# Activations of the wide products: high and low half of a depth block side by side in one tensor, chunk by chunk

## The chip, the cores and the metric

The kernel runs on one core of a Trainium2 chip. The metric is the device time of one execution in microseconds, median of several runs.

## The reference

One inference step of a one-layer hybrid decoder for two request groups that share their weights: a prompt of 1024 tokens and a sample group of 8 × 4 tokens, 1056 tokens together. Model width 1024, all in float32:

```python
q, kc, vc, ks, vs, kw, vw, gn, u, v, ga, gb = mixer_inputs(rms_norm(x, g_mix), w_in, pos)
o_a = nsa_prompt(...)            # or nsa_sample(...): sparse attention, three branches
x = x + merge_branches(o_a, gmlp_spatial(u, v, ...), ga, gb, w_a, w_b, w_out)
x = x + cross_attend(rms_norm(x, g_cross), mk, mv, w_cq, w_co)
x = x + swiglu(rms_norm(x, g_ffn), w_gate, w_up, w_down)    # hidden width 2816
y = rms_norm(x, g_final)
```

The kernel also returns new cache rows and memory keys and values. What matters here are the wide products, those of all 1056 tokens with `w_in`, the two branch matrices, `w_out`, `w_cq`, `w_co`, `w_gate`, `w_up` and `w_down`.

## The kernel before

Activations lie feature-major: feature block k (128 features) on the partitions, tokens along the free dimension. T = 1056 tokens are cut into CH = 3 chunks of C = 352, so that one chunk's product fits one bank of 512 floats. The model width gives KD = 8 depth blocks.

A product runs in reduced-precision float32 with both operands split in a rounded high half and the rest. `SplitStream` streams the weights: SyncE loads a tile of 128 output columns (line 126), ScalarE (or GpSimd in the first product) rounds it into `w_hi` (lines 140 and 144), GpSimd subtracts to make `w_lo` (line 152), with two slots each. `SplitStream.terms` (lines 185 to 194) then issues, for each depth block, three matmuls into the same bank: `hi·w_hi` (line 191), `lo·w_hi` (192) and `hi·w_lo` (193). Each has 352 moving columns and loads its own 128×128 weights first. `multiply_tile` (line 196) does this for the three chunks of an output tile, and `multiply` loops over pairs of tiles. `multiply_pair` (line 209) starts the first product: it takes two tiles chunk by chunk, so its groups go c0, c0, c1, c1, c2, c2.

The activations' halves are made before each product: `Parts.round` (ScalarE, lines 410 to 416) writes `hi`, `Parts.rest` (VectorE, lines 418 to 425) writes `lo`, one call per chunk, eight operations each. In the first product the same stands inside `project` (lines 767 and 844). There are these pairs: `mix_hi`, `mix_lo` (product with `w_in`), `mid_hi`, `mid_lo` (branches, `w_out`, `w_cq`), `tail_hi`, `tail_lo` (`w_co`, `w_gate`, `w_up`), each `[128, 8, 1056]`; and `a_hi`, `a_lo`, `[128, 4, 1056]`, the hidden activations of the feed-forward part. `sb` places a tensor at the left end of the on-chip memory, `sb_right` at the right end, each behind the last one placed.

`feed_forward` (line 2227) goes through the 22 hidden blocks in groups of four (the last has two): gate and up tiles of the group, whose results VectorE joins to `up` and splits into `a_hi` and `a_lo` (lines 2390 and 2392), then the down product of the group, added into `xT` (line 2403). The last group's down product is cut in other chunks, 512, 384 and 160 tokens (`LAST`), interleaved with the final norm. TensorE executes in the order written: a group's gate and up products are issued behind the down product of the group before. VectorE's writes into `a` wait for the gate product of their own group (`st.done`).

Of the kernel before, what the change touches and what calls it, by code (L numbers as in the profile page):

```python
# [7 lines left out]
ALU = mybir.AluOpType  # L8
# [6 lines left out]
P = 128  # L15
# [244 lines left out]
def products(ps, hi, lo, depth=KD):  # L260

    return lambda b, c: [(ps[b][:, 0:C], 0, [(hi[:, k, cols(c)], lo[:, k, cols(c)]) for k in range(depth)])]

# [5 lines left out]
def cols(c):  # L269
    return slice(c * C, c * C + C)  # L270
# [132 lines left out]
class Parts:  # L403
# [6 lines left out]
    def round(self, act, c):  # L410
        for k in range(KD):
            hi, x = self.hi[:, k, cols(c)], self.src[k][:, cols(c)]
            if self.gain is None:
                act.copy(hi, x).then_inc(self.rounded, 1)
            else:
                act.mul(hi, x, self.gain[:, k:k + 1]).then_inc(self.rounded, 1)

    def rest(self, dve, c):
        for k in range(KD):
            hi, lo, x = self.hi[:, k, cols(c)].bitcast(F32), self.lo[:, k, cols(c)], self.src[k][:, cols(c)]  # L420
            dve.wait_ge(self.rounded, KD * c + k + 1)
            if self.gain is None:
                dve.tensor_tensor(lo, x, hi, ALU.subtract).then_inc(self.split, 1)  # L423
            else:
                dve.scalar_tensor_tensor(lo, x, self.gain[:, k:k + 1], hi, ALU.mult, ALU.subtract).then_inc(self.split, 1)
# [67 lines left out]
def build(nc, i, o):  # L493
    with ExitStack() as top, nc.allow_non_contiguous_dma(reason="small tables"):
# [12 lines left out]
        def sb(ctx, name, shape, dt=F32):  # L507
            return ctx.enter_context(nc.sbuf_tensor(name, shape, dt))
# [17 lines left out]
        def halved(ctx, name):  # L526

            return sb(ctx, f"{name}_hi", [P, KD, T], F32R), sb(ctx, f"{name}_lo", [P, KD, T], F32R)

        with ExitStack() as mid:  # L530
# [3 lines left out]
            with ExitStack() as mix:  # L534
# [30 lines left out]
                with ExitStack() as att:  # L565
# [10 lines left out]
                    st.place_halves(sb_right, wide, "mid", KD, (1,))  # L576
                    hi, lo = (sb_right(wide, f"mid_{x}", [P, KD, T], F32R) for x in ("hi", "lo"))
                    to_out = Parts(sem, "out", [qk[:, k] for k in range(KD)], hi, lo)
# [23 lines left out]
            st.place_halves(sb_right, tail, "tail", KD, (1,))  # L602
            hi, lo = (sb_right(tail, f"tail_{x}", [P, KD, T], F32R) for x in ("hi", "lo"))
            late = LateNorm(sem, "ffn", xT, hi, lo, gains[:, G_FFN], ones, eps, flat(qk[:, 8:10, :]), sb_right(tail, "ffn_sq", [P, C])[:])
# [6 lines left out]
def project(nc, i, sem, sb, banks, xT, x_kept, hi, lo, qk, uv, gr, gate_kept, ident, ones, eps, gains, g, mem):  # L611
# [5 lines left out]
    with ExitStack() as ctx:  # L617
# [32 lines left out]
        with nc.Block() as block:  # L650
# [86 lines left out]
            def _(act):  # L737
# [19 lines left out]
                for c in range(CH):  # L757
                    for t in range(3 * c, 3 * c + 3):
                        take_rows(act, act.copy, 0, t)
                    if c == 0:  # L760
                        act.wait_ge(gain_set, 1)
                    if c == 2:
                        square_rows(0)
                    for h in range(2):
                        act.wait_ge(taken[h], 3 * c + 3)
                    for k in range(KD):
                        act.mul(hi[:, k, cols(c)], xT[:, k, cols(c)], gains[:, g, k:k + 1]).then_inc(rounded, 1)
                square_rows(1)
# [34 lines left out]
            def _(dve):  # L803
# [28 lines left out]
                for c in range(CH):  # L832
# [9 lines left out]
                    for k in range(KD):  # L842
                        dve.wait_ge(rounded, KD * c + k + 1)
                        dve.scalar_tensor_tensor(lo[:, k, cols(c)], xT[:, k, cols(c)], gains[:, g, k:k + 1],
                                                 hi[:, k, cols(c)].bitcast(F32), ALU.mult, ALU.subtract).then_inc(split, 1)
                keep_roots(0)
# [1177 lines left out]
def merge(nc, i, sem, sb, banks, st, oT, uv, qk, hi, lo, gate_kept, ahead):  # L2024
# [3 lines left out]
    with ExitStack() as ctx:  # L2028
# [8 lines left out]
        with nc.Block() as block:  # L2037
# [18 lines left out]
            @block.tensor  # L2056
            def _(pe):
                groups = lambda b, c: [
                    (ps[2 * b + m][:, 0:C], 4 * m, [(hi[:, 4 * m + k, cols(c)], lo[:, 4 * m + k, cols(c)]) for k in range(4)]) for m in range(2)]
                for m in range(2):  # L2060
                    st.multiply_tile(pe, 0, 0, m, groups, by_k=parts.split if m == 0 else None)
                st.multiply(pe, 2, KD - 2, groups)
# [164 lines left out]
def feed_forward(nc, i, o, sem, sb, st, m0, late, xT, qk, ident, eps):  # L2227
# [5 lines left out]
    with ExitStack() as ctx:  # L2233
        a_hi, a_lo = (sb(ctx, f"a_{x}", [P, FF_DEPTH, T], F32R) for x in ("hi", "lo"))
        gate, up = (qk[:, n, :].rearrange("p (c t) -> p c t", c=CH) for n in range(2))
# [22 lines left out]
        last_at, last_f, last_size = plan[-1][1:]  # L2258
        last_q = CH * last_at

        with nc.Block() as block:
# [35 lines left out]
            def _(pe):  # L2297
# [19 lines left out]
                for q in range(KD * CH):  # L2317
# [5 lines left out]
                    pe.wait_ge(st.freed, st.sets + last_q + max(q - 3, 0))  # L2323
                    st.terms(pe, n // 4, [(ps[q % 4][:, 0:t1 - t0], last_size * (n % 4), [(a_hi[:, k, t0:t1], a_lo[:, k, t0:t1]) for k in range(last_size)])])
                    if q in TURN_AFTER:
# [40 lines left out]
            def _(dve):  # L2366
# [4 lines left out]
                def hidden(it, n, f, first):  # L2371
# [8 lines left out]
                    for c in range(CH):  # L2380
                        q, p = 3 * first + CH + c, 9 * (f + n + 1) + 3 * c
                        to_hi, to_lo = (flat(x[:, bass.ds(it + n, 1), cols(c)]) for x in (a_hi, a_lo))
                        dve.wait_ge(st.done, 6 * it + (q + 7))
# [405 lines left out]
```

## Time and profile before

| | |
|---|---|
| median of 3 runs | 2215.38 us (2214.71 to 2215.53) |
| span of the profiled execution | 2214.8 us |
| TensorE busy | 2118.7 us (96%) |
| VectorE, ScalarE, GpSimd busy | 929.5, 551.1, 611.8 us |
| DMA | 175.77 MB, mean 79 GB/s |

The profile is of one execution. The span goes from its first to its last instruction. A matmul's recorded length (0.32 us for 352 columns) overlaps with its neighbours', so a busy TensorE is not one at its peak: how fast it goes is seen from the distance of starts. PEld are the weight loads, DVE is VectorE, ACT ScalarE, POOL GpSimd. In the table by stretch the clock is the granted TensorE clock as a share of 2.4 GHz.

### The profile page before, as it was taken

What the parts mean: (1) busy time and instruction counts of PE and PEld (TensorE: products, weight loads), DVE (VectorE), ACT (ScalarE), POOL (GpSimd) and SP (SyncE); (2) the same over time, 40 slices, a digit from 0 to 9 for tenths busy, and PEclk for the clock granted to TensorE, in tenths of its full rate; (3) what the DMA queues carried; (4) which work ended last, traced back from release to release, by engine and by line L of the source; (5) the groups of instructions that cost most, each with busy time, mean ns of one, the idle gap of its engine ahead of it and who ended that gap; (6) DMA issues with size and microseconds to landing.
All of it is one profiled execution on the core that took longest, in us unless ns stands there. A gap on an engine that the chain in (4) does not pass through costs nothing. (4 is left out here: it accounts for less than half of the span.)

```text
span 2214.8 us, 38450 instructions
## 1 busy us (share of the span) xinstructions
PE 2118.7 (96%) x14076; PEld 1962.7 (89%) x14076; DVE 929.5 (42%) x1958; ACT 551.1 (25%) x1151; POOL 611.8 (28%) x531
## 2 busy tenths in 40 slices
PE   7999999988989999799999988999999999999998
PEld 6999999965855767599999878999999999999997
DVE  4111111186336676455661346563333333333335
ACT  5002211122326655222030332221111111111112
POOL 2233322245224444412212322212212122121220
PEclk9999999999979999899999999999999999999999
DMA  6212222394323000544212432110211112111121
GB/s 199 55 47 62 72 90 93 127 262 151 90 62 136 1 2 1 142 146 146 85 39 67 191 120 62 46 49 29 67 31 55 48 33 62 33 53 48 33 62 78
DMA packets 206648, 175.77 MB, mean 79 GB/s; under 512 B 25867, under 2 KB 186348, under 8 KB 205963
## 3 DMA queue, kind: packets, MB, share of 16 engines
q1 hardware_dynamic: 197450, 152.96, 22.7%
q10 hardware_dynamic: 4448, 11.81, 1.5%
q0 software_dynamic: 4640, 9.61, 1.5%
q8 instruction: 61, 1.00, 0.2%
q14 instruction: 49, 0.39, 0.1%
HBM read 147.02 MB, written 27.39 MB: 79 GB/s over the span
## 5 line engine op out<-in xcount | busy, mean ns | idle before, releaser
L152 POOL TENSOR_TENSOR tail_w_lo<-mem_last_slot,tail_w_hi 128x1024 fp32r<-128x1024 f32 (+1 forms) x94 | 183.3, 1950 | 689.8 <-ACT tail_w_hi L140 689.8
L191 PE MATMUL ff_psum<-tail_hi,tail_w_hi 128*128 128x352 f32 x1056 | 341.2, 323 | 1.0 <-PEq L2112 1.0
L192 PE MATMUL ff_psum<-tail_lo,tail_w_hi 128*128 128x352 f32 x1056 | 338.5, 321 | 0.0
L193 PE MATMUL ff_psum<-tail_hi,tail_w_lo 128*128 128x352 f32 x1056 | 338.2, 320 | 0.0
L191 PE MATMUL bank<-mix_hi,in_w_hi 128*128 128x352 f32 x840 | 271.9, 324 | 1.3 <-issue 1.3
L192 PE MATMUL bank<-mix_lo,in_w_hi 128*128 128x352 f32 x840 | 270.0, 321 | 0.0
L193 PE MATMUL bank<-mix_hi,in_w_lo 128*128 128x352 f32 x840 | 269.9, 321 | 0.0
L140 ACT CAST tail_w_hi<-mem_last_slot 128x1024 fp32r<-128x1024 f32 (+1 forms) x94 | 81.2, 863 | 509.3 <-PE ff_psum L193 433.4
L191 PEld LDWEIGHTS ff_psum<-tail_hi,tail_w_hi 128*128 128x128 f32 x1056 | 198.1, 188 | 2.0 <-issue 1.5
L192 PEld LDWEIGHTS ff_psum<-tail_lo,tail_w_hi 128*128 128x128 f32 x1056 | 198.4, 188 | 0.1
L193 PEld LDWEIGHTS ff_psum<-tail_hi,tail_w_lo 128*128 128x128 f32 x1056 | 197.9, 187 | 0.0
L191 PE MATMUL bank<-mid_hi,mid_w_hi 128*128 128x352 f32 x576 | 187.3, 325 | 6.9 <-DVE mid_lo L423 3.6
L192 PE MATMUL bank<-mid_lo,mid_w_hi 128*128 128x352 f32 x576 | 185.2, 322 | 0.0
L193 PE MATMUL bank<-mid_hi,mid_w_lo 128*128 128x352 f32 x576 | 185.2, 321 | 0.0
L191 PE MATMUL ff_psum<-a_hi,tail_w_hi 128*128 128x352 f32 (+3 forms) x528 | 171.1, 324 | 0.8 <-DVE qk L2385 0.8
L192 PE MATMUL ff_psum<-a_lo,tail_w_hi 128*128 128x352 f32 (+3 forms) x528 | 171.0, 324 | 0.0
L193 PE MATMUL ff_psum<-a_hi,tail_w_lo 128*128 128x352 f32 (+3 forms) x528 | 170.9, 324 | 0.0
L191 PEld LDWEIGHTS bank<-mix_hi,in_w_hi 128*128 128x128 f32 x840 | 158.1, 188 | 1.7 <-issue 1.6
L192 PEld LDWEIGHTS bank<-mix_lo,in_w_hi 128*128 128x128 f32 x840 | 158.4, 189 | 0.0
L193 PEld LDWEIGHTS bank<-mix_hi,in_w_lo 128*128 128x128 f32 x840 | 158.0, 188 | 0.0
L2403 DVE TENSOR_TENSOR xT<-xT,ff_psum 128x352 f32 x120 | 62.6, 521 | 155.4 <-PE ff_psum L193 155.4
L152 POOL TENSOR_TENSOR mid_w_lo<-mid_raw,mid_w_hi 128x1024 fp32r<-128x1024 f32 x24 | 59.9, 2495 | 208.2 <-ACT mid_w_hi L140 208.2
(394 smaller groups left out, 3822.2 us busy)
## 6 DMA issues: line engine op xcount, KB each, us to landing
in_raw<-w_in SPq DMA_DIRECT2D x70, 256.0 KB, 3.2
mem_last_slot<-w_gate SPq DMA_DIRECT2D x44, 256.0 KB, 3.2
mem_last_slot<-w_up SPq DMA_DIRECT2D x44, 256.0 KB, 3.3
mem_last_slot<-w_down SPq DMA_DIRECT2D x80, 128.0 KB, 2.2
gate_kept<-x_first ACTq DMA_DIRECT2D x16, 528.0 KB, 2.7
uv<-gate_kept SPq DMA_DIRECT2D x16, 528.0 KB, 4.6
mem_ring<-cache_mem_v SPq DMA_DIRECT2D x8, 1024.0 KB, 13.2
mem_ring<-cache_mem_k SPq DMA_DIRECT2D x7, 1024.0 KB, 7.0
```

Of the source, the lines that this page charges most:

```text
L140: eng.copy(self.w_hi[m % 2][:, 0:depth], self.raw[:, m % 2, 0:depth]).then_inc(self.rounded, 1)
L152: pool.tensor_tensor(lo, raw, hi.bitcast(F32), ALU.subtract).then_inc(self.split, 1)
L191: pe.matmul(out, hi, x_hi, start=k == 0, stop=False)
L192: pe.matmul(out, hi, x_lo, start=False, stop=False)
L193: last = pe.matmul(out, lo, x_hi, start=False, stop=k == len(terms) - 1)
L2403: return dve.tensor_tensor(x, x, ps[b][:, 0:C], ALU.add)
```

## The change

The two halves of a product's activations become views of one tensor. Its elements are ordered chunk, depth block, half, token: behind the 352 high values of a block's chunk lie its 352 low values, then the next block's. All accesses change from `hi[:, k, cols(c)]` to `hi[:, c, k]`. In the feed-forward part `a_hi` and `a_lo` do the same with depth 4, except for the last group, whose chunks are cut otherwise: `last_hi` and `last_lo` see the same memory as two halves, each block by block with 1056 tokens in a row. No instruction is added or taken away.

```diff
 def products(ps, hi, lo, depth=KD):
 
-    return lambda b, c: [(ps[b][:, 0:C], 0, [(hi[:, k, cols(c)], lo[:, k, cols(c)]) for k in range(depth)])]
+    return lambda b, c: [(ps[b][:, 0:C], 0, [(hi[:, c, k], lo[:, c, k]) for k in range(depth)])]
+
+
+def side_by_side(sb, ctx, name, depth):
+
+    n = 2 * CH * depth * C
+    both = sb(ctx, f"{name}_hi_lo", [P, n], F32R)[:, 0:n].rearrange("p (c k h t) -> p c k h t", c=CH, k=depth, h=2)
+    return both[:, :, :, 0], both[:, :, :, 1]
...
     def round(self, act, c):
         for k in range(KD):
-            hi, x = self.hi[:, k, cols(c)], self.src[k][:, cols(c)]
+            hi, x = self.hi[:, c, k], self.src[k][:, cols(c)]
...
     def rest(self, dve, c):
         for k in range(KD):
-            hi, lo, x = self.hi[:, k, cols(c)].bitcast(F32), self.lo[:, k, cols(c)], self.src[k][:, cols(c)]
+            hi, lo, x = self.hi[:, c, k].bitcast(F32), self.lo[:, c, k], self.src[k][:, cols(c)]
...
-                    hi, lo = (sb_right(wide, f"mid_{x}", [P, KD, T], F32R) for x in ("hi", "lo"))
+                    hi, lo = side_by_side(sb_right, wide, "mid", KD)
...
-            hi, lo = (sb_right(tail, f"tail_{x}", [P, KD, T], F32R) for x in ("hi", "lo"))
+            hi, lo = side_by_side(sb_right, tail, "tail", KD)
...
-        a_hi, a_lo = (sb(ctx, f"a_{x}", [P, FF_DEPTH, T], F32R) for x in ("hi", "lo"))
+        n = 2 * FF_DEPTH * T
+        a = sb(ctx, "a_hi_lo", [P, n], F32R)[:, 0:n]
+        a_hi, a_lo = (a.rearrange("p (c k h t) -> p c k h t", c=CH, k=FF_DEPTH, h=2)[:, :, :, h] for h in range(2))
+        a = a.rearrange("p (h x) -> p h x", h=2)
...
+        last_hi, last_lo = (a[:, h].rearrange("p (k t) -> p k t", t=T)[:, 0:last_size] for h in range(2))
...
-                    st.terms(pe, n // 4, [(ps[q % 4][:, 0:t1 - t0], last_size * (n % 4), [(a_hi[:, k, t0:t1], a_lo[:, k, t0:t1]) for k in range(last_size)])])
+                    st.terms(pe, n // 4, [(ps[q % 4][:, 0:t1 - t0], last_size * (n % 4), [(last_hi[:, k, t0:t1], last_lo[:, k, t0:t1]) for k in range(last_size)])])
...
-                        to_hi, to_lo = (flat(x[:, bass.ds(it + n, 1), cols(c)]) for x in (a_hi, a_lo))
+                        if f == last_f:
+                            to_hi, to_lo = (flat(x[:, bass.ds(it + n, 1), cols(c)]) for x in (last_hi, last_lo))
+                        else:
+                            to_hi, to_lo = (flat(x[:, c, bass.ds(it + n, 1)]) for x in (a_hi, a_lo))
```

The same edit is made where the first product writes its halves, in `halved` (`mix`), and in the groups of `merge`.

## Rows read from the trace of the kernel before

**Rows 1.** The page's head and its busy times by engine

```profile
span 2214.8 us, 38450 instructions
...
PE 2118.7 (96%) x14076; PEld 1962.7 (89%) x14076; DVE 929.5 (42%) x1958; ACT 551.1 (25%) x1151; POOL 611.8 (28%) x531
```

**Rows 2.** The page's chain that ended last, by engine, share of the span

```profile
PE 35%; DVE 0%; ACT 0%; issue 0%; DVEq 0%
```

**Rows 3.** Table by stretch: length, busy us (count) of PE, PEld, DVE, ACT, POOL, clock, DMA

```profile
1667.20:2172.40 505.20, 505.20 (x3170) 505.13 (x3168) 176.34 (x306) 69.06 (x102) 110.77 (x60) 1.00 0.16 47
```

**Rows 4.** Groups by form on PE: first term of each wide product

```profile
L191 PE MATMUL ff_psum<-tail_hi,tail_w_hi 128*128 128x352 f32 x1056 | 341.2, 323 | 1.0 <-PEq L2112 1.0
...
L191 PE MATMUL bank<-mix_hi,in_w_hi 128*128 128x352 f32 x840 | 271.9, 324 | 1.3 <-issue 1.3
...
L191 PE MATMUL bank<-mid_hi,mid_w_hi 128*128 128x352 f32 x576 | 187.3, 325 | 6.9 <-DVE mid_lo L423 3.6 <-DVEq L230 2.2 <-PEq L2112 1.0
...
L191 PE MATMUL ff_psum<-a_hi,tail_w_hi 128*128 128x352 f32 x480 | 154.6, 322 | 0.0
...
L191 PE MATMUL bank<-tail_hi,tail_w_hi 128*128 128x352 f32 x192 | 62.1, 323 | 3.8 <-DVE tail_lo L423 3.8
```

**Rows 5.** Timeline of PE, 1575 to 1714 us: start, length (us); starts of three products

```profile
1575.68 0.33 PE L191 MATMUL ff_psum<-tail_hi,tail_w_hi 128*128 128x352 f32 x1
...
1667.26 0.32 PE L191 MATMUL ff_psum<-a_hi,tail_w_hi 128*128 128x352 f32 x1
...
1713.43 0.33 PE L191 MATMUL ff_psum<-tail_hi,tail_w_hi 128*128 128x352 f32 x1
```

**Rows 6.** Timeline of PE, 36.9 to 38.4 us: first terms of k = 0 to 3, chunk 1

```profile
36.91 0.33 PE L191 MATMUL bank<-mix_hi,in_w_hi 128*128 128x352 f32 x1
...
37.41 0.32 PE L191 MATMUL bank<-mix_hi,in_w_hi 128*128 128x352 f32 x1
...
37.88 0.33 PE L191 MATMUL bank<-mix_hi,in_w_hi 128*128 128x352 f32 x1
...
38.38 0.32 PE L191 MATMUL bank<-mix_hi,in_w_hi 128*128 128x352 f32 x1
```

**Rows 7.** Timeline of PE, 55.1 to 56.6 us: first terms of k = 1 to 4, chunk 0

```profile
55.14 0.32 PE L191 MATMUL bank<-mix_hi,in_w_hi 128*128 128x352 f32 x1
...
55.63 0.32 PE L191 MATMUL bank<-mix_hi,in_w_hi 128*128 128x352 f32 x1
...
56.10 0.33 PE L191 MATMUL bank<-mix_hi,in_w_hi 128*128 128x352 f32 x1
...
56.59 0.32 PE L191 MATMUL bank<-mix_hi,in_w_hi 128*128 128x352 f32 x1
```

**Rows 8.** Timeline of PE, 58.5 to 70.1 us: first matmul of four groups in a row

```profile
58.53 0.33 PE L191 MATMUL bank<-mix_hi,in_w_hi 128*128 128x352 f32 x1
...
62.41 0.32 PE L191 MATMUL bank<-mix_hi,in_w_hi 128*128 128x352 f32 x1
...
66.25 0.32 PE L191 MATMUL bank<-mix_hi,in_w_hi 128*128 128x352 f32 x1
...
70.09 0.32 PE L191 MATMUL bank<-mix_hi,in_w_hi 128*128 128x352 f32 x1
```

**Rows 9.** Groups by form on DVE: writers of the halves

```profile
L2390 DVE CAST a_hi<-qk 128x352 f32 x63 | 59.2, 940 | 9.9 <-DVE qk L2388 1.8
...
L2392 DVE TENSOR_TENSOR a_lo<-qk,a_hi 128x352 f32 x63 | 33.1, 526 | 7.8 <-DVE a_hi L2390 0.2
...
L423 DVE TENSOR_TENSOR tail_lo<-qk,tail_hi 128x352 fp32r<-128x352 f32 x24 | 12.6, 597 | 1.7 <-ACT tail_hi L414 1.7
```

**Rows 10.** Waits of PE: us in total, times, longest us

```profile
PE bank L191 <- DVE tail_lo L423: 3.8, 2, 2.0
PE bank L191 <- DVE mid_lo L423: 3.6, 2, 2.9
```

More of the change, by code:

```diff
@@ L526, in halved @@
         def halved(ctx, name):
-            return sb(ctx, f"{name}_hi", [P, KD, T], F32R), sb(ctx, f"{name}_lo", [P, KD, T], F32R)
+            return side_by_side(sb, ctx, name, KD)
         with ExitStack() as mid:
@@ L766, in _ @@
                     for k in range(KD):
-                        act.mul(hi[:, k, cols(c)], xT[:, k, cols(c)], gains[:, g, k:k + 1]).then_inc(rounded, 1)
+                        act.mul(hi[:, c, k], xT[:, k, cols(c)], gains[:, g, k:k + 1]).then_inc(rounded, 1)
                 square_rows(1)
@@ L843, in _ @@
                         dve.wait_ge(rounded, KD * c + k + 1)
-                        dve.scalar_tensor_tensor(lo[:, k, cols(c)], xT[:, k, cols(c)], gains[:, g, k:k + 1],
-                                                 hi[:, k, cols(c)].bitcast(F32), ALU.mult, ALU.subtract).then_inc(split, 1)
+                        dve.scalar_tensor_tensor(lo[:, c, k], xT[:, k, cols(c)], gains[:, g, k:k + 1],
+                                                 hi[:, c, k].bitcast(F32), ALU.mult, ALU.subtract).then_inc(split, 1)
                 keep_roots(0)
@@ L2058, in _ @@
                 groups = lambda b, c: [
-                    (ps[2 * b + m][:, 0:C], 4 * m, [(hi[:, 4 * m + k, cols(c)], lo[:, 4 * m + k, cols(c)]) for k in range(4)]) for m in range(2)]
+                    (ps[2 * b + m][:, 0:C], 4 * m, [(hi[:, c, 4 * m + k], lo[:, c, 4 * m + k]) for k in range(4)]) for m in range(2)]
                 for m in range(2):
```

## The prediction

> **What bounds the kernel now.** I read the page's busy times first: TensorE is busy for 2118.7 of 2214.8 us [rows 1]. The chain of waits ends in the products of the feed-forward part, PE 35% and every other engine 0% [rows 2]. Then the table by stretch: from 1667.2 to 2172.4 us PE is busy for all 505.20 us at a granted clock of 1.00, that is at the 2.4 GHz level, with DVE at 176.34 and ACT at 69.06 us [rows 3]. There is nothing to hide behind and no gap to close; time changes here only if the step from one matmul to the next changes. The list of groups by form gives their number [rows 4]: a product is three terms (`hi·w_hi`, `lo·w_hi`, `hi·w_lo`, lines 191 to 193), so the depth-8 products have 3 × (840 + 576 + 192 + 1056) = 7992 matmuls of 352 columns, and the chunked down products 3 × 480 = 1440. The "mean ns" of those rows (322 to 325) is not the step, since matmuls overlap; the step comes from starts in the timeline. A gate/up block starts at 1575.68 and its 576 matmuls end where the down product starts, at 1667.26: 91.58 us / 576 = 158.99 ns. The 288 of the down product run to 1713.43: 46.17 / 288 = 160.3 ns [rows 5]. So 7992 × 0.159 + 1440 × 0.1603 = 1501 us of the span are these steps. 352 columns at 2.4 GHz are 146.7 ns, so 12.3 ns of each step (13.6 in the down product) are something else. One nanosecond on the depth-8 step is 8.0 us.
>
> **What the change takes away and adds.** No instruction: the same matmuls, roundings and subtractions, waits and DMAs in the same order on the same queues. Both halves together still take 67,584 bytes of a partition (33,792 for `a`), so no other tensor moves. Each operand is still 352 contiguous values. What differs is where each operand starts. Count in units of one chunk row, 352 × 4 = 1408 bytes. Before, `hi` of block k, chunk c starts at unit 3k + c, and `lo` 24 units further (12 in `a`), an even number: the three matmuls of one k all read an even unit or all an odd one, and the next k is the other kind. After, `hi` starts at unit 2(8c + k), always even, and `lo` at the unit behind it, always odd: every k reads even, odd, even. In `a`, 2(4c + k) does the same.
>
> **Does the step depend on that?** The trace has a place that answers in part. After a gap the step is slower for some groups, and there the triples of one group alternate. Chunk 1 (36.91 us): starts of the first term at 36.91, 37.41, 37.88, 38.38, so triples of 0.50, 0.47, 0.50 us; k = 0 and 2, odd units, are slow [rows 6]. Chunk 0 (from k = 1): 55.14, 55.63, 56.10, 56.59, so 0.49, 0.47, 0.49; again the odd units (k = 1, 3) are slow, though now k is odd [rows 7]. It goes with 3k + c, not with k, and the weights know nothing of c. So where the moving operand starts does enter the step, by some 20 ns in a triple at this place.
>
> The Trainium skill, "SBUF — State Buffer", section "Who interferes with whom", says that "PE and ACT never wait on anyone" and gives TensorE two independent read ports, one for the moving operand and one for weights. By that rule no address matters and the change is worth exactly 0; all the chance would go to "within 0.2%". Rows 6 and 7 speak against it here, with 0.47 against 0.50 us for the same work.
>
> The same "after a gap" passage also shows that the pace is not set by addresses alone: groups start at 58.53, 62.41, 66.25, 70.09, that is 3.88, 3.84 and 3.84 us for 24 matmuls (161.7 and 160.0 ns), before it settles at the 158.99 above, with one layout throughout [rows 8, 5]. And the down product, whose `a` lies at another distance from its weights (left end against right end of the memory; `mix` and `mid` lie a whole number of 256 bytes from theirs, by the sizes of the tensors between), stays at 160.3 [rows 5]; it also waits more often, each 12 matmuls instead of 24, so that it may be either.
>
> **The sum.** (1) The passages after a gap: the odd triples cost 0.495, the even ones 0.475 (means of rows 6 and 7). If a matmul costs by its own unit, a triple goes from (0.495 + 0.475) / 2 = 0.485 to (2 × 0.475 + 0.495) / 3 = 0.482 us, 3 ns less; eight such groups of 8 triples in the program, an estimate (a few at the start of each product on fresh activations), make 64 × 3 ns = 0.2 us. (2) The settled step of the 7992: in 10 ns of resolution its triples don't differ, and even-odd-even occurs nowhere in the trace, so its price has to be bounded. Upwards, the nearest row is the next slower pace that this instruction shows at full clock for long, 160.3 ns: +1.32 × 7992 = +10.5 us. The far end is the pace after a gap held throughout, 161.7: +2.7 × 7992 = +21.6 us. Downwards nothing excludes a gain: no row is below 158.99, so I take the same 1.32 ns the other way, -10.5 us; the far end is all that lies over 146.7 ns, 12.3 × 7992 + 13.6 × 1440 = 118 us. I take 0, the settled pace itself [rows 5] being the nearest row: the same instruction reads the same two kinds of unit, and only their order differs. (3) The down product: same reasoning, +-1.3 × 1440 = +-1.9 us, taken as 0. Its last part (512, 384 and 160 columns) is unchanged, because `last_hi` and `last_lo` start where `a_hi` and `a_lo` started before. (4) DVE and ACT write and read the halves at new places: 63 and 3 casts and subtractions into `a` and 24 a stage in `tail` [rows 9]. Cost 0 on the path in the settled stages: DVE idles for 505 - 176 = 329 us of that stretch [rows 3]. If the cover is gone, as at the start of a product, PE waits for `lo` for 3.8 and 3.6 us in all [rows 10]; 10% on those operations would be under 0.8 us. The offsets that DVE computes in its loops change their multiplier (1056 to 704), not their number that I can see; bound 0 to 0.1 us for each of 22 passes, hidden likewise. (5) The last group writes `a` in another form over what the earlier down product read; the write already waits for a matmul issued behind that product, so no wait is added.
>
> Sum: -0.2 us on the profiled span of 2214.8, 2214.6. The runs' median of 2215.38 is 0.6 us over the span, so 2215.2 us. About 0.2%, 4.4 us, is what a measurement of this kernel can tell from no change; that is 0.55 ns on the depth-8 step.
>
> **Rivals.** *Slower: the new order breaks the rhythm.* Before, the kind of unit changes at one step in three; after, at two in three. If a change of kind is what costs, or if the settled pace is a rhythm of six matmuls (even triple, odd triple) that even-odd-even can't keep, the 7992 go to the pace of the down product: 2215.4 + 10.5 = 2225.9 us. It decides from +0.55 ns a step. For it: the pace does slip by 1 to 2.7 ns with one and the same code [rows 8]. Against it: 158.99 holds over 576 matmuls across changes of chunk and tile, where the order of units is broken as well [rows 5].
>
> *Faster: the high half always starts on the better kind of unit.* Two of three matmuls read `hi`. If even is the cheap kind in the settled pace as it is in rows 6 and 7, or if a low half straight behind its high half shortens the hand-over in those 12.3 ns, the step falls; by the mirrored bound to 157.7 ns, 2215.4 - 10.5 = 2204.9 us. Against it: before, half of all triples are even throughout, and in the settled stretch I can't see that they are quicker.
>
> *It does nothing at all:* reads are served at one rate wherever they start, and rows 6 and 7 are a matter of how the queue fills after a gap. Then 2215.4 us. It shares a bound with the forecast.
>
> **How the numbers follow.** Forecast with the last rival (within 0.2%: 2211.0 to 2219.8) 0.42; faster 0.32; slower 0.26. The signed cases hold more than half, so the forecast's own range is 2211 to 2220. For 8 in 10 it reaches into both: down to 2202 (-13, the mirrored bound on the 7992 and the 1440 and a little) and up to 2227 (+12.4, the pace of the down product and as much on that product itself). What is left out, a tenth on each side, is a step above 160.5 or below 157.4 ns.
>
> **What would show it.** Instruction counts, DMA rows and DVE, ACT and POOL busy times stay as they are. The step: starts of a gate/up block and of its down product, again over 576 and 288 matmuls; 159.0 +- 0.5 means the forecast, 160.3 the slower rival, 157.7 the faster. In the passage after a gap the alternation of 0.47 and 0.50 has to vanish, all triples being alike; if it stays, the kind of unit was not its cause. The prediction is wrong if the settled step moves by over 0.55 ns, or if PE shows new idle time before a product, which would be (4) or (5).

## The result and the profile after

The changed kernel takes 2227.25 us (median of 5 runs, 2225.61 to 2232.96) against 2215.53 us (2214.71 to 2218.56) for the kernel before on the same chip: ratio 1.0052, 95% interval 1.0038 to 1.0065. It is slower by 11.7 us. Timed again later (six runs, below) it is slower by 6.7 us, ratio 1.0030, 1.0017 to 1.0043.

The head of the page after, its busy times and the share of the chain that ended last, against [rows 1, 2]:

```profile
span 2231.3 us, 38450 instructions
...
PE 2131.8 (96%) x14076; PEld 1977.5 (89%) x14076; DVE 929.1 (42%) x1958; ACT 551.4 (25%) x1151; POOL 611.3 (27%) x531
...
PE 34%; DVE 0%; ACT 0%; issue 0%; DVEq 0%
```

Same number of instructions, same counts on each engine, VectorE, ScalarE and GpSimd within 0.5 us of before. Only PE and PEld are busier, by 13.1 and 14.8 us, and the chain is PE's as before. The table by stretch, for a stretch of the feed-forward part as long as the one of [rows 3] (columns as there):

```profile
1681.90:2187.10 505.20, 505.20 (x3159) 505.20 (x3158) 175.89 (x306) 69.09 (x102) 110.82 (x60) 1.00 0.16 47
```

PE is busy for all of it at clock 1.00, as before, but starts 3159 matmuls in 505.20 us instead of 3170: 0.35% fewer. There is no idle time to explain; the step is longer. The timeline of PE, starts of a gate/up block, of its down product and of the next block, against [rows 5]:

```profile
1589.77 0.33 PE L191 MATMUL ff_psum<-tail_hi_lo,tail_w_hi 128*128 128x352 f32 x1
...
1681.93 0.32 PE L191 MATMUL ff_psum<-a_hi_lo,tail_w_hi 128*128 128x352 f32 x1
...
1728.02 0.33 PE L191 MATMUL ff_psum<-tail_hi_lo,tail_w_hi 128*128 128x352 f32 x1
```

92.16 us / 576 = 160.00 ns (158.99 before), and 46.09 / 288 = 160.03 ns (160.3 before). The same 160.00 is found over 504 matmuls in a row of the first product and of a middle one. So, with 160.00 against 158.99 in all products of depth 8, 1.01 x 7992 - 0.27 x 1440 = +7.7 us come from the step.

The passage after the first gap in the first product, first terms of one group, against [rows 6, 7], and the first matmuls of four groups in a row after the next gap, against [rows 8]:

```profile
38.25 0.32 PE L191 MATMUL bank<-mix_hi_lo,in_w_hi 128*128 128x352 f32 x1
...
38.73 0.33 PE L191 MATMUL bank<-mix_hi_lo,in_w_hi 128*128 128x352 f32 x1
...
39.21 0.32 PE L191 MATMUL bank<-mix_hi_lo,in_w_hi 128*128 128x352 f32 x1
...
39.69 0.33 PE L191 MATMUL bank<-mix_hi_lo,in_w_hi 128*128 128x352 f32 x1
...
40.17 0.32 PE L191 MATMUL bank<-mix_hi_lo,in_w_hi 128*128 128x352 f32 x1
```

```profile
59.77 0.33 PE L191 MATMUL bank<-mix_hi_lo,in_w_hi 128*128 128x352 f32 x1
...
63.62 0.33 PE L191 MATMUL bank<-mix_hi_lo,in_w_hi 128*128 128x352 f32 x1
...
67.45 0.33 PE L191 MATMUL bank<-mix_hi_lo,in_w_hi 128*128 128x352 f32 x1
...
71.30 0.33 PE L191 MATMUL bank<-mix_hi_lo,in_w_hi 128*128 128x352 f32 x1
```

Four triples of 0.48 us each: the alternation of 0.47 and 0.50 is gone. And groups of 3.85, 3.83 and 3.85 us follow: the pace is at 160 ns at once and stays there, where before it went from 161.7 over 160.0 to 158.99.

The writers of the halves on VectorE, groups by form, against [rows 9], and PE's waits for them, against [rows 10]:

```profile
L2404 DVE CAST a_hi_lo<-qk 128x352 f32 x63 | 59.3, 941 | 9.8 <-DVE qk L2402 1.8
...
L2406 DVE TENSOR_TENSOR a_hi_lo<-qk,a_hi_lo 128x352 f32 x63 | 33.1, 526 | 9.2 <-DVE a_hi_lo L2404 0.2
...
L430 DVE TENSOR_TENSOR tail_hi_lo<-qk,tail_hi_lo 128x352 fp32r<-128x352 f32 x24 | 12.6, 597 | 1.7 <-ACT tail_hi_lo L421 1.7
```

```profile
PE bank L191 <- DVE tail_hi_lo L430: 3.7, 2, 2.0
...
PE bank L191 <- DVE mid_hi_lo L430: 2.9, 1, 2.9
```

941, 526 and 597 ns, within 1 ns of before, and waits of 3.7 and 2.9 us instead of 3.8 and 3.6. These rows show nothing new off PE.

The steps leave 4 us of the 11.7 us open. The lengths of the stretches in the profiled runs, each from its first matmul to the first one of what follows (us; "repeat" is the second timing's profile, "last" the kernel at the end of this document):

```
                           before   after  repeat    last
first product (mix)         411.6   415.1   412.2   409.6
attention between           513.2   519.8   517.9   513.5
branches, w_out, w_cq       284.8   288.0   287.6   286.7
cross-attention between     108.5   108.3   108.2   109.2
w_co and first gate/up      189.3   190.4   190.4   189.0
the feed-forward part       677.4   679.7   679.7   673.3
```

The attention stretch has none of the changed matmuls. Over the kernels of this document it lies anywhere from 511.5 to 519.8 us, with a mean granted clock of 0.93 to 0.95 in it; the shortest, 511.5, belongs to a kernel that is the change moved by 128 bytes. The four kernels in which that clock was lowest (0.934 to 0.938, both profiles of the change among them) have the four longest stretches, 517.8 to 519.8 us; the other ten, at 0.940 to 0.950, take 511.5 to 515.9 us. So I take its 6.6 us for scatter of the clock, which these rows fit and no run isolates; the changed kernel's profiled run, 2232.96 us, is also the slowest of its five. That the median of those five runs holds 4 us more than the steps explain, and the repeat 1 us less, was not settled further.

### The profile page after: what moved, and what is told of

It reads as the page before. It is cut to its first block and busy times, and to the rows that moved or that the text cites. A ratio compares the mean times of both kernels' runs of the same rounds, so it can differ in the third digit from the quotient of the medians.

```text
span 2231.3 us, 38450 instructions
## 1 busy us (share of the span) xinstructions
PE 2131.8 (96%) x14076; PEld 1977.5 (89%) x14076; DVE 929.1 (42%) x1958; ACT 551.4 (25%) x1151; POOL 611.3 (27%) x531
## 5 line engine op out<-in xcount | busy, mean ns | idle before, releaser
L191 PE MATMUL ff_psum<-tail_hi_lo,tail_w_hi 128*128 128x352 f32 x1056 | 343.2, 325 | 1.0 <-PEq L2119 1.0
L192 PE MATMUL ff_psum<-tail_hi_lo,tail_w_hi 128*128 128x352 f32 x1056 | 339.0, 321 | 0.0
L193 PE MATMUL ff_psum<-tail_hi_lo,tail_w_lo 128*128 128x352 f32 x1056 | 338.0, 320 | 0.0
L191 PE MATMUL bank<-mix_hi_lo,in_w_hi 128*128 128x352 f32 x840 | 274.2, 326 | 1.5 <-issue 1.5
L192 PE MATMUL bank<-mix_hi_lo,in_w_hi 128*128 128x352 f32 x840 | 270.8, 322 | 0.0
L193 PE MATMUL bank<-mix_hi_lo,in_w_lo 128*128 128x352 f32 x840 | 269.9, 321 | 0.0
L192 PEld LDWEIGHTS ff_psum<-tail_hi_lo,tail_w_hi 128*128 128x128 f32 x1056 | 200.4, 190 | 0.1
L191 PEld LDWEIGHTS ff_psum<-tail_hi_lo,tail_w_hi 128*128 128x128 f32 x1056 | 197.8, 187 | 2.0 <-issue 1.5
L193 PEld LDWEIGHTS ff_psum<-tail_hi_lo,tail_w_lo 128*128 128x128 f32 x1056 | 198.2, 188 | 0.0
L191 PE MATMUL bank<-mid_hi_lo,mid_w_hi 128*128 128x352 f32 x576 | 189.4, 329 | 6.2 <-DVE mid_hi_lo L430 2.9
L192 PE MATMUL bank<-mid_hi_lo,mid_w_hi 128*128 128x352 f32 x576 | 186.7, 324 | 0.0
L193 PE MATMUL bank<-mid_hi_lo,mid_w_lo 128*128 128x352 f32 x576 | 186.1, 323 | 0.0
L191 PE MATMUL ff_psum<-a_hi_lo,tail_w_hi 128*128 128x352 f32 (+3 forms) x528 | 171.6, 325 | 0.8 <-DVE qk L2399 0.8
L192 PE MATMUL ff_psum<-a_hi_lo,tail_w_hi 128*128 128x352 f32 (+3 forms) x528 | 170.4, 323 | 0.0
L192 PEld LDWEIGHTS bank<-mix_hi_lo,in_w_hi 128*128 128x128 f32 x840 | 160.6, 191 | 0.0
L191 PEld LDWEIGHTS bank<-mix_hi_lo,in_w_hi 128*128 128x128 f32 x840 | 158.3, 188 | 1.9 <-issue 1.8
```

What stands on the lines that cost most here:

```text
L191: pe.matmul(out, hi, x_hi, start=k == 0, stop=False)
L192: pe.matmul(out, hi, x_lo, start=False, stop=False)
L193: last = pe.matmul(out, lo, x_hi, start=False, stop=k == len(terms) - 1)
```

## The experiments

In what follows a row's **kind** is the distance of its start from the start of the weights, modulo 256 bytes: *even* is 0, *odd* is 128. A chunk row is 11 x 128 bytes, so the units of the prediction are these kinds. A block's three matmuls read hi, lo, hi. Before: all even or all odd, block by block in turn. After: even, odd, even in each block. In the down product of both kernels 64 bytes are added to these.

My theory: the pace of the stream follows the sequence of kinds. Rival one: it is the neighbourhood, a low half straight behind its high half, or the order chunk by chunk. Rival two: absolute addresses count. Since the products run one after the other without touching each other's data, one kernel can try four layouts. Below, a name stands for a pair and its products: mix (first product), mid (branches, `w_out`, `w_cq`), tail (`w_co`, gate and up), and a (down product). All were made with one class of views, in which `at` gives the place of the high row and `apart` the distance of its low row, in floats:

```diff
+class Rows:
+    def __init__(self, of, at):
+        self.of, self.at = of, at
+    def __getitem__(self, where):
+        _, c, k = where
+        at = self.at(c, k)
+        return self.of[:, at:at + C]
...
+    both = sb(ctx, f"{name}_hi_lo", [P, n], F32R)
+    return Rows(both, at), Rows(both, lambda c, k: at(c, k) + apart)
```

**Four layouts at once.** Mix has the order of the kernel before with `lo` 128 bytes further; mid has, chunk by chunk, eight high rows and then eight low rows; tail is the change with 128 bytes left free behind each high row; `a` is as before but 192 bytes further.

```diff
+    n, at, apart = {
+        "mix": (2 * depth * T + 64, lambda c, k: k * T + c * C, depth * T + 32),
+        "mid": (2 * CH * depth * C, lambda c, k: (2 * c * depth + k) * C, depth * C),
+        "tail": (CH * depth * (2 * C + 32), lambda c, k: (c * depth + k) * (2 * C + 32), C + 32),
+    }[name]
...
+        a = sb(ctx, "a_hi_lo", [P, 2 * FF_DEPTH * T + 64], F32R)[:, 48:48 + 2 * FF_DEPTH * T]
```

> Three products with three layouts, read by their settled step (distance of starts over whole products). Units of 128 bytes: a start is even or odd. Product with w_in (mix): layout of before, only the low half 128 bytes further, so that hi and lo of a block are of unlike kind, as after the change, while the order stays as before. Middle products (mid): chunk by chunk, but the 8 high blocks of a chunk first and then its 8 low ones, so hi and lo are of like kind and blocks alternate. Last products (tail): side by side as after, with 128 bytes of padding behind each high block, so that lo is of hi's kind and blocks alternate. Theory 'unlike kinds in one triple': 160.0 ns in mix, 159.0 in mid and tail. Rival 'closeness or chunk order': 159.0 in mix, 160.0 in tail, and in mid 160.0 if chunk order is the cause. Down product: layout of before, its start moved by 192 bytes so that it lies a multiple of 256 bytes from the weights like the other products: 159.0 instead of 160.3 if the distance to the weights matters, 160.3 if not. Whole time by the first theory: 2220, by the rival 2222 (before 2215.5).

The timeline of PE in this kernel: first terms 576 matmuls apart in mix, then a gate/up block, its down product and the next block:

```profile
76.22 0.33 PE L191 MATMUL bank<-mix_hi_lo,in_w_hi 128*128 128x352 f32 x1
...
169.34 0.33 PE L191 MATMUL bank<-mix_hi_lo,in_w_hi 128*128 128x352 f32 x1
...
1583.86 0.32 PE L191 MATMUL ff_psum<-tail_hi_lo,tail_w_hi 128*128 128x352 f32 x1
...
1675.38 0.32 PE L191 MATMUL ff_psum<-a_hi_lo,tail_w_hi 128*128 128x352 f32 x1
...
1721.20 0.32 PE L191 MATMUL ff_psum<-tail_hi_lo,tail_w_hi 128*128 128x352 f32 x1
```

Mix: 93.12 / 576 = 161.67 ns, with the order of before and the low half moved by 128 bytes. Tail: 91.52 / 576 = 158.89 ns, with high and low side by side and chunk by chunk as in the change and only the kinds set back. Down: 45.82 / 288 = 159.1 instead of 160.3 ns. Mid goes at 158.9 in `w_out` and `w_cq`, but at 161.1 in the branches, and so does the first gate/up block of tail, with the layout of the 158.89; two paces of one layout come up again below. So rival one falls: where blocks of one kind alternate, the pace of before is reached with high and low side by side and chunk by chunk too; where the kinds are mixed within a block, it is not, though order and neighbours are those of before.

**Moved by 64 bytes, and all of one kind.** Mix: the layout of before, 64 bytes further. Mid: rows of 1088 floats, so that chunks 0 and 2 are all even and chunk 1 all odd. Tail: all even. `a` as before.

```diff
+        "mix": (2 * depth * T + 64, lambda c, k: 16 + k * T + c * C, depth * T),
+        "mid": (2 * depth * (T + 32), lambda c, k: k * (T + 32) + c * C, depth * (T + 32)),
+        "tail": (CH * depth * 2 * (C + 32), lambda c, k: (c * depth + k) * 2 * (C + 32), C + 32),
```

> Mix: layout of before, everything moved by 64 bytes against the weights: 160.3 ns as in the down product of before if the distance to the weights matters, 159.0 if not. Mid: layout of before with rows of 1088 instead of 1056 floats, so that all blocks of a chunk, high and low, start on units of one kind: 159.0 by 'unlike kinds in one triple' (there is none), 160.0 if it is the alternation from block to block that keeps the faster step. Tail: side by side with 128 bytes of padding behind each half, all starts of one kind: 159.0 by the first theory, 160.0 by the alternation theory and by closeness. Down product: layout of before as control, 160.3 ns. Whole time 2216 to 2224.

First matmuls of four groups in a row in mid (chunks 0, 1, 2, 0), timeline of PE:

```profile
1002.40 0.32 PE L191 MATMUL bank<-mid_hi_lo,mid_w_hi 128*128 128x352 f32 x1
...
1006.24 0.32 PE L191 MATMUL bank<-mid_hi_lo,mid_w_hi 128*128 128x352 f32 x1
...
1010.04 0.32 PE L191 MATMUL bank<-mid_hi_lo,mid_w_hi 128*128 128x352 f32 x1
...
1013.88 0.32 PE L191 MATMUL bank<-mid_hi_lo,mid_w_hi 128*128 128x352 f32 x1
```

Even groups take 3.84 us (160.0 ns a matmul), the odd one 3.80 (158.3). Tail, all even, goes at 160.00; mix at 160.2, as the down product of before does, which has the same 64 bytes. So no change of kind at all (all even) is as slow as the change's two in three, and the down product's 160.3 was its place and not its waits.

**The change with its rows padded.** All four pairs as tail in the first experiment: blocks in turn even and odd again.

```diff
+        a = sb(ctx, "a_hi_lo", [P, CH * FF_DEPTH * (2 * C + 32)], F32R)
+        a_hi, a_lo = (a[:, 0:CH * FF_DEPTH * (2 * C + 32)].rearrange("p (c k x) -> p c k x", c=CH, k=FF_DEPTH)[:, :, :, h:h + C] for h in (0, C + 32))
```

> The change with 128 bytes of padding behind each high block in all four tensors, so that lo is of hi's kind and blocks alternate in kind as before; everything else as after. If unlike kinds in a triple are the cause: 159.0 ns in mix, mid and tail, some 160 in the down product, and the time of before, 2215.5 +- 3. If closeness or the chunk order is the cause: 160.0 ns everywhere and 2224 to 2227.

2223.03 us against 2218.33, ratio 1.0019 (1.0004 to 1.0035): not as fast as before, by 4.2 us. The timeline shows why; two gate/up blocks of the same kernel, each with the start of its down product:

```profile
1580.46 0.33 PE L191 MATMUL ff_psum<-tail_hi_lo,tail_w_hi 128*128 128x352 f32 x1
...
1673.27 0.32 PE L191 MATMUL ff_psum<-a_hi_lo,tail_w_hi 128*128 128x352 f32 x1
...
1719.36 0.33 PE L191 MATMUL ff_psum<-tail_hi_lo,tail_w_hi 128*128 128x352 f32 x1
...
1810.88 0.32 PE L191 MATMUL ff_psum<-a_hi_lo,tail_w_hi 128*128 128x352 f32 x1
```

92.81 / 576 = 161.13 ns in one block, 91.52 / 576 = 158.89 in the next, and so in turn, with one and the same layout and code. The product of `w_co` goes at 161.1 too; with 2.14 ns more on 504 of its matmuls and on 1440 of the gate/up blocks, and 0.5 us less in the down product, the steps add up to 3.7 us. There are two rhythms for this sequence, and either can hold for a whole product. In the kernel before, two of three changes of chunk repeat a kind, and there the pace went from 161.7 to 158.99 on its own [rows 8, 5]; here the turn of even and odd never breaks within a product. That the repeats are what ends the slower rhythm is a guess that no run tests.

**The change, 128 bytes further from the weights.** Odd, even, odd in each block, by moving the activations in mid, tail and `a`, and in mix by moving the weights (the gap of 32 floats).

```diff
+            sb(ctx, f"{name}_gap", [P, 32])
...
+        "mid": (2 * CH * depth * C + 64, lambda c, k: 32 + (c * depth + k) * 2 * C, C),
+        "tail": (2 * CH * depth * C + 64, lambda c, k: 32 + (c * depth + k) * 2 * C, C),
...
+        a = sb(ctx, "a_hi_lo", [P, n + 64], F32R)[:, 16:16 + n]
```

> The change as it is, moved by 128 bytes against its weights, so that the order of kinds is odd, even, odd instead of even, odd, even. In mix it is the weights that move (128 bytes left free ahead of them) and the activations stay; in mid, tail and the down product the activations move. If only the distance between activations and weights counts, mix, mid and tail show one and the same step; if the address itself counts, mix stays at 160.0 ns and differs from mid and tail. The step by 'each matmul pays by its own kind' (even 160.0, odd 158.3 as chunks 1 of the last run): (2 x 158.3 + 160.0) / 3 = 158.9, and the time of before, 2215 to 2218 on a chip like the last one; by 'unlike kinds in one triple are what costs': 160.0 or more, and 2224 or more.

2244.03 us (2240.58 to 2245.52) against 2215.92: ratio 1.0128 (1.0111 to 1.0145). The timeline, a block, its down product and the next (`terms` is a line lower in this file):

```profile
1589.02 0.33 PE L192 MATMUL ff_psum<-tail_hi_lo,tail_w_hi 128*128 128x352 f32 x1
...
1682.46 0.33 PE L192 MATMUL ff_psum<-a_hi_lo,tail_w_hi 128*128 128x352 f32 x1
...
1729.18 0.33 PE L192 MATMUL ff_psum<-tail_hi_lo,tail_w_hi 128*128 128x352 f32 x1
```

93.44 / 576 = 162.22 and 46.72 / 288 = 162.2 ns; mix, with its activations where the change has them and its weights moved, 93.44 / 576 = 162.22 as well. So it is the distance from the weights that counts, not the address: rival two falls. (162.22 - 158.99) x 7992 + 1.9 x 1440 = 28.5 us; measured 28.1. This is the firmest link between step and time: 128 bytes turn +0.5% into +1.3%.

**All of one kind, other offsets.** Mid all odd and tail all at 64 bytes; mix as before, 32 bytes further. Then, in a second kernel, mid all at 192 bytes, tail as mid of the first experiment, mix 96 bytes further, `a` all odd.

```diff
+        "mix": (2 * depth * T + 64, lambda c, k: 8 + k * T + c * C, depth * T),
+        "mid": (2 * CH * depth * 384 + 64, lambda c, k: (c * depth + k) * 768 + 32, 384),
+        "tail": (2 * CH * depth * 384 + 64, lambda c, k: (c * depth + k) * 768 + 16, 384),
```

> One look at other distances from the weights, each half-row padded to 1536 bytes so that all starts of a stage have one distance modulo 256. Mid: 128 bytes (all odd): 158.3 ns in all three chunks if the kind alone decides, as in chunk 1 of the run with even blocks; 159 to 160 if that was a matter of the chunk. Tail: 64 bytes: 159 to 161; no theory gives a number. Mix: layout of before moved by 32 bytes: between 159.0 (unmoved) and 160.2 (moved by 64) if the distance works smoothly. Down product as after the change: 160.05.

```diff
+        "mix": (2 * depth * T + 64, lambda c, k: 24 + k * T + c * C, depth * T),
+        "mid": (2 * CH * depth * 384 + 64, lambda c, k: (c * depth + k) * 768 + 48, 384),
+        "tail": (2 * CH * depth * C, lambda c, k: (2 * c * depth + k) * C, depth * C),
...
+        a_hi, a_lo = (a[:, 16:16 + CH * FF_DEPTH * 768].rearrange("p (c k h x) -> p c k h x", c=CH, k=FF_DEPTH, h=2)[:, :, :, h, 0:C] for h in range(2))
```

> Mid: all starts 192 bytes from the weights modulo 256; tail: planes (high blocks of a chunk, then its low ones), 158.9 ns as mid had with this layout; mix: layout of before moved by 96 bytes: 159 to 160.5. Down product: all starts odd, 128 bytes from the weights: 158.3 ns instead of 160.3 if the kind alone decides there too, which over 1440 matmuls is 2.9 us.

All odd was expected at 158.3. Mid of the first kernel, three groups in a row:

```profile
959.59 0.33 PE L191 MATMUL bank<-mid_hi_lo,mid_w_hi 128*128 128x352 f32 x1
...
963.59 0.33 PE L191 MATMUL bank<-mid_hi_lo,mid_w_hi 128*128 128x352 f32 x1
...
967.59 0.33 PE L191 MATMUL bank<-mid_hi_lo,mid_w_hi 128*128 128x352 f32 x1
```

4.00 us a group, 166.7 ns, all through the branches and again in `w_cq`: the slowest pace seen in these products at full clock. But `w_out`, between them in the same kernel, with its rows at the same places, goes at the fast pace; two of its groups in a row:

```profile
1074.65 0.32 PE L191 MATMUL bank<-mid_hi_lo,mid_w_hi 128*128 128x352 f32 x1
...
1078.45 0.32 PE L191 MATMUL bank<-mid_hi_lo,mid_w_hi 128*128 128x352 f32 x1
```

3.80 us, 158.3 ns, in 22 groups. Down product of the second kernel, its first matmul and that of the next block:

```profile
1683.26 0.32 PE L191 MATMUL ff_psum<-a_hi_lo,tail_w_hi 128*128 128x352 f32 x1
...
1728.86 0.32 PE L191 MATMUL ff_psum<-tail_hi_lo,tail_w_hi 128*128 128x352 f32 x1
```

45.60 / 288 = 158.33, the fastest as well. Again one sequence with two rhythms, now 5% apart. The others: 160.00 for all at 64 and all at 192 bytes and for mix moved by 32, 162.0 for mix moved by 96, 158.89 for tail.

**The order of the three terms.** The change with hi·w_lo issued before lo·w_hi, so even, even, odd.

```diff
-                pe.matmul(out, hi, x_lo, ...)
-                last = pe.matmul(out, lo, x_hi, ...)
+                pe.matmul(out, lo, x_hi, ...)
+                last = pe.matmul(out, hi, x_lo, ...)
```

> The change with the order of the three matmuls altered to hi*w_hi, hi*w_lo, lo*w_hi, so that the kinds go even, even, odd. If only the number of even and odd starts counted, the settled step stays at 160.0 ns. If the order in which unlike kinds and weights follow each other counts, it differs: 158 to 162. (The order of adding changes the last bits of the result only.)

Block and down product start at 1584.03 and 1676.19 us: 160.00 ns, the change's own pace. The number of changes of kind is the same in this order, as it is in odd, even, odd, which takes 162.2; so that number alone does not set the pace. As an endless sequence of kinds, even, even, odd is the change's own, begun one matmul later; from these two beginnings it goes at one pace.

**Only `a` moved, in the kernel before.** By 192 bytes, so that it lies a multiple of 256 from its weights.

```diff
-        a_hi, a_lo = (sb(ctx, f"a_{x}", [P, FF_DEPTH, T], F32R) for x in ("hi", "lo"))
+        a = sb(ctx, "a_hi_lo", [P, 2 * FF_DEPTH * T + 64], F32R)[:, 48:48 + 2 * FF_DEPTH * T].rearrange("p (h k t) -> p h k t", h=2, k=FF_DEPTH)
+        a_hi, a_lo = (a[:, h] for h in range(2))
```

> The kernel before with one edit: the hidden activations of the down product start 192 bytes further, so that they lie a multiple of 256 bytes from their weights as all other products do. By the distance theory the down product goes from 160.3 to 159.07 ns as in the first experiment and nothing else moves: 1.25 ns x 1440 = 1.8 us less than before. If the distance is not the cause, no change.

Step as expected, 159.1 instead of 160.3 ns (45.81 us / 288). Time 2218.37 against 2217.84, ratio 1.0 (0.9991 to 1.0009): the 1.8 us are too little to be measured.

**The change again,** unaltered.

> The changed kernel once more, timed beside the one before on one chip, to size the part that its steps explain: 1.03 ns x 7992 - 0.3 x 1440 = 7.8 us. If nothing else changed, 2223 to 2225 against 2215 to 2216; the first comparison gave 11.7, and what is over 7.8 would be the granted clock (0.979 to 0.983 from run to run) or a cause that the steps don't show.

2224.52 us (2221.61 to 2228.73) against 2217.84: ratio 1.0030 (1.0017 to 1.0043), +6.7 us, steps of 160.00 and 160.0 ns. Spans of its runs with a granted clock of 0.982 or 0.983 are 2219.9 to 2223.5 us, those of before 2213.5 to 2217.0: some 7 us, about the steps' sum.

**Towards a faster kernel.** If all odd is the quickest when it is entered rightly, chunk 0 may lead in with blocks in turn even and odd, and chunks 1 and 2 be all odd, as all of `a`. The second kernel differs in mid: all odd but for one block.

```diff
+    at = lambda c, k: (k * C if c == 0 else 5664 + ((c - 1) * depth + k) * 768)
+    return Rows(both, at), Rows(both, lambda c, k: at(c, k) + (8 * C if c == 0 else 384))
```

> An attempt at a kernel that beats both. All four pairs: chunk 0 has its eight high rows and then its eight low rows (blocks alternate even and odd, like kinds in a block); chunks 1 and 2 have every row at an odd distance, 128 bytes off a multiple of 256; the down product's rows are all odd, as where 158.33 ns was seen. If the all-odd pace is 158.3 whenever it is entered out of an alternating chunk: groups of chunk 0 at 158.9, those of chunks 1 and 2 at 158.3, so 158.5 on the 7992 (-0.46 x 7992 = -3.7 us) and 158.3 on the 1440 of the down product (-2.0 x 1440 = -2.8 us), together -6.5 us, ratio 0.997. If all-odd falls into its slow rhythm at this entry: 166.7 on two thirds of the 7992, +41 us, ratio 1.019.

```diff
+    if name != "mid":
+        n, lo = 17984, lambda c: 8 * C if c == 0 else 384
+        at = lambda c, k: (k * C if c == 0 else 5664 + ((c - 1) * depth + k) * 768)
+    else:
+        n, lo = 2 * CH * depth * 384 + 64, lambda c: 384
+        at = lambda c, k: (c * depth + k) * 768 + (0 if c == 0 and k == 0 else 32)
```

> The same, but in the middle products all rows are at an odd distance save those of block 0 of chunk 0, one triple in 24. If one even triple is enough to lead all-odd into its fast rhythm: 158.3 there. If it needs a whole chunk: 166.7 there, 1728 matmuls, +14 us on the other kernel's time. Elsewhere as that kernel.

2227.12 us against 2217.5, ratio 1.0051 (1.0031 to 1.0071), instead of the 0.997 hoped for, and 2231.3 in one run of the second kernel. Four groups in a row in mix of the first (chunks 0, 1, 2, 0):

```profile
64.23 0.32 PE L191 MATMUL bank<-mix_hi_lo,in_w_hi 128*128 128x352 f32 x1
...
68.10 0.33 PE L191 MATMUL bank<-mix_hi_lo,in_w_hi 128*128 128x352 f32 x1
...
72.10 0.33 PE L191 MATMUL bank<-mix_hi_lo,in_w_hi 128*128 128x352 f32 x1
...
76.10 0.32 PE L191 MATMUL bank<-mix_hi_lo,in_w_hi 128*128 128x352 f32 x1
```

3.87, 4.00 and 4.00 us: the slow rhythm, in all of mix and in both kernels, 11.6 us more than before. But the feed-forward part of the same kernel, with the same layout, takes 673.4 us instead of 677.4, at 158.52 and 158.33 ns, as expected. Mid of the second kernel, two groups in a row:

```profile
969.24 0.32 PE L191 MATMUL bank<-mid_hi_lo,mid_w_hi 128*128 128x352 f32 x1
...
973.04 0.32 PE L191 MATMUL bank<-mid_hi_lo,mid_w_hi 128*128 128x352 f32 x1
```

3.80 us, the fast rhythm, and so in all three products of mid. Whether the one even block in 24 led into it is not shown: `w_out` found it above with no even block at all. The product of `w_co`, with one layout in both kernels, has groups of 3.80 us in its odd chunks in the first and of 4.00 in the second. The rhythm thus is no property of the layout alone. What decides may lie in how the stream comes into the product; no run isolates it, and I found no rule.

The last kernel keeps that layout only in tail and `a`, where both had found the fast rhythm, and has before's in mix and mid.

```diff
+    if name != "tail":
+        n, lo = 2 * depth * T, lambda c: depth * T
+        at = lambda c, k: k * T + c * C
```

> The layout of the two runs before it only where both found its fast rhythm: the tail products (chunk 0 alternating, chunks 1 and 2 all odd) and the down product (all odd). The first and the middle products have the layout of the kernel before. If the feed-forward part goes at 158.5 and 158.3 ns again, its 677.4 us in the kernel before become 673.4, and the time is 4 us lower, ratio 0.998, if the product of w_co too falls into the fast rhythm; with that in the slow rhythm, as in the second of those runs, 3 us are given back and the ratio is 0.9995. If the fast rhythm of the feed-forward part hung on what ran before it, 576 matmuls a group at up to 164 ns: +12 us, ratio 1.005.

2213.35 us (12 runs, 2210.27 to 2217.93) against 2217.71 (17 runs): ratio 0.9981, 0.9971 to 0.999. It is 4.4 us faster than the kernel before, and so than the changed one. The page's head and busy times, and the timeline of a block, its down product and the next:

```profile
span 2211.0 us, 38450 instructions
...
PE 2111.7 (96%) x14076; PEld 1957.8 (89%) x14076; DVE 929.3 (42%) x1958; ACT 551.1 (25%) x1151; POOL 611.7 (28%) x531
```

```profile
1575.33 0.32 PE L191 MATMUL ff_psum<-tail_hi_lo,tail_w_hi 128*128 128x352 f32 x1
...
1666.64 0.32 PE L191 MATMUL ff_psum<-a_hi_lo,tail_w_hi 128*128 128x352 f32 x1
...
1712.24 0.32 PE L191 MATMUL ff_psum<-tail_hi_lo,tail_w_hi 128*128 128x352 f32 x1
```

91.31 / 576 = 158.52 and 45.60 / 288 = 158.33 ns; 673.3 us for the feed-forward part, 4.1 less than before, about the whole gain. Only this run's trace shows the rhythm; that the other eleven found it is inferred from their times.

## Why the prediction was wrong, step by step

**What bounds the kernel** held: no gap opened or closed, and the part of the time that can be traced to the change, 7.7 us, is the step.

**(2), the settled step, failed.** I took its change as 0, "the same instruction reads the same two kinds of unit, and only their order differs". The order does count: 158.99 became 160.00 ns, +1.01 x 7992 = +8.1 us, nearly twice the 0.55 ns that I had named as the sign of being wrong. The bound of +-1.32 ns held it, since the pace I took it from, the down product's, also came from where the rows lie (64 bytes off); the far end of 161.7 would not have held for odd, even, odd (162.2) or the slow all-odd rhythm (166.7). The rows that spoke against 0 were at hand: [rows 5 to 8] show three paces for one layout and alternating triples. I read them as a matter of gaps, and gave the zero the largest chance.

**The slower rival came nearest**, at +1.01 instead of +1.32 ns. Of its two reasons the one on the rhythm ("a rhythm of six matmuls (even triple, odd triple) that even-odd-even can't keep") fits: the pace follows the sequence of kinds, though not by it alone, and there are rhythms. That it is one of six matmuls was not shown. Its other reason, that each change of kind costs, fell: all even has none and takes 160.0. **The faster rival** fell too: even is no cheaper kind in a settled stream (all even 160.0), and a low half behind its high half gains nothing (tail of the first experiment, 158.89).

**(1), the passage after a gap,** was right in that the alternation of 0.47 and 0.50 us vanished. But its price was worked out matmul by matmul, by the kind that each reads, and that is not how it goes: 0.48 us a triple, at once the settled pace of the new order.

**(3), the down product,** taken as 0, is -0.27 x 1440 = -0.4 us. My doubt whether its 160.3 ns came from its waits or its distance from the weights is settled: moving `a` by 192 bytes alone gave 159.1.

**(4) and (5)** held, within 1 ns an operation and with no new wait.

**The page of the Trainium skill** that I weighed, "SBUF — State Buffer", "Who interferes with whom", by which, as I read it, the change would be worth 0, is not borne out by these traces: with two independent read ports that never wait, where the activations lie against the weights should not change the step, and it does, from 158.3 to 162.2 ns in settled streams, with 166.7 in the slow rhythm.

**The range.** The measured 2227.25 us lies 0.25 us above its upper end, 2227, and well above the forecast's own 2220. The end was also written too low: by its own terms it is 2215.4 + 12.4 = 2227.8. That the range was nearly wide enough is luck, since the steps alone give 2215.4 + 7.7 = 2223.1. What is above that I can't tell from the scatter of the attention stretch.

## What to carry to other kernels

When TensorE is busy all the time, read the step from starts over hundreds of matmuls, in each product by itself; a step that differs between products of the same shape, or right after a gap, is a sign that place counts, and a relayout with no change of instructions is then not free. Compare the start of each moving row with that of its weights modulo 256 bytes before and after, and measure the new sequence instead of taking the old pace. A few floats of padding or a shifted base are cheap trials, but look at every product in the trace, since the same layout can run at two paces.

## What the runs showed of the hardware

Paces of one stream of matmuls (128x128 weights loaded for each, 352 columns, clock 1.00), by the distances of the rows from the weights:

```
kinds, block by block                  ns a matmul
even x3, odd x3 in turn                158.9 / 161.1  two rhythms
even, odd, even (and even, even, odd)  160.0
odd, even, odd                         162.2
even, odd in turn, matmul by matmul    161.7
all even                               160.0
all odd                                158.3 / 166.7  two rhythms
all at 64, or all at 192 bytes         160.0
before's order, 64 bytes further       160.2
```

I had expected none of this: an offset of 128 bytes is worth up to 2% of a product (158.99 against 162.2 ns), and one layout can go at 158.3 or at 166.7 ns, for 84 and for 88 us on end in one and the same kernel. What in the chip makes it was not shown. That the reads of the moving rows and of the next weights get in each other's way would fit the dependence on their distance, but no run here separates the two, and no run tells what sets the rhythm at the entry.
